# Gated recurrence: both directions of a head in one level product

## The diff under test

The loop runs over four heads instead of eight groups. At a level one query tile and one key tile of 512 columns hold both directions: the halves that the forward direction doesn't use belong to the backward one. So a level has one product (key tile against query tile) and one masked copy for both directions, with one mask for both; the diagonal product takes the sum of both keys, which GpSimd adds; the value product takes one score tile per head. A level's two tiles are written by two GpSimd subtractions over the two running sums, each with two directions in its access pattern, and there are two pairs of such tiles. The keys replace the gates in place. The value product of a head is placed one step into the next head, and weight splits, gate tiles, scans, transposes and state updates have new places in the loops of each engine.

```diff
+    for n in range(5):
         w = 1 << n
         same = (row // (2 * w)) == (col // (2 * w))
-        parts[f"lvf{n}"] = (same & (row % (2 * w) < w) & (col % (2 * w) >= w)).astype(np.float32)
-        parts[f"lvb{n}"] = (same & (row % (2 * w) >= w) & (col % (2 * w) < w)).astype(np.float32)
+        parts[f"lv{n}"] = (same & ((row // w) != (col // w))).astype(np.float32)
...
-        G_KEY = (ar(27), tile(cmp_bias, 3))
-        G_SUM = (ar(28), acc[:, :])
-        G_X = (ar(29), ar(30), tile(sq, 0), tile(sq, 2))
-        N_X = len(G_X)
-        G_END = ar(31)
+        SUM_AT = (27, 29)
+        X_QUERY = (ar(31), acc[:, :])
+        X_KEY = (tile(sq, 0), level_keys[:, :])
+        G_END = tile(sq, 2)
...
+        def both_ways(at, apart, n, width):
 
             w = 1 << n
-            v = a.rearrange("p (b w) -> p b w", w=2 * w)
-            left, right = v[:, :, 0:w], v[:, :, w:2 * w]
-            return (right, left) if d == 0 else (left, right)
+            return bass.AP(arena, at, [[32 * S, P], [2 * w, S // (2 * w)], [apart, 2], [width, w]])
+
+        def split_halves(a, n):
+
+            return a.rearrange("p (b h w) -> p b h w", h=2, w=1 << n)
...
         def rec_floor(eng, g):
 
-            if g >= 2:
-                eng.wait_ge(level_mm, 8 * (g - 1))
-            f = ar(FG + 4 * (g % 2) + g // 2)
-            nc.vector.tensor_scalar(G_KEY[g % 2], f, -1.0, 1.0, ALU.mult, ALU.add)
-            if g >= 2:
-                eng.wait_ge(level_diff, 7 * (g - 1))
+            if g >= 4:
+                eng.wait_ge(level_diff, 2 * LEVELS * (g // 2 - 1))
+            f = key_of(g)
+            nc.vector.tensor_scalar(sum_of(g), f, 1e-19, None, ALU.max)
+            nc.vector.tensor_scalar(f, f, -1.0, 1.0, ALU.mult, ALU.add).then_inc(floor_out, 1)
...
+        def diagonal_keys(eng, h):
+
+            eng.wait_ge(floor_out, 2 * h + 2)
+            if h:
+                eng.wait_ge(level_mm, 8 * h - 1)
+            nc.gpsimd.tensor_tensor(X_KEY[0], key_of(2 * h), key_of(2 * h + 1), ALU.add).then_inc(diag_keys, 1)
+
+        def level_sub(eng, h, n):
+
             if n == 0:
-                eng.wait_ge(sum_out, g + 1)
-            if e >= N_X:
-                g0, n0 = divmod(e - N_X, LEVELS)
-                eng.wait_ge(level_mm, 8 * g0 + n0 + 2)
-            w = 1 << n
-            s = G_SUM[g % 2].rearrange("p (b w) -> p b w", w=2 * w)
-            mid_at = w - 1 if g % 2 == 0 else w
-            nc.gpsimd.tensor_tensor(G_X[e % N_X].rearrange("p (b w) -> p b w", w=2 * w), s,
-                                    s[:, :, mid_at:mid_at + 1].to_broadcast([P, S // (2 * w), 2 * w]),
-                                    ALU.subtract).then_inc(level_diff, 1)
-
-        def level_exps(eng, g, n):
-            e = LEVELS * g + n
-            eng.wait_ge(level_diff, e + 1)
-            for half, sign in zip(halves(G_X[e % N_X], n, g % 2), (1.0, -1.0)):
-                ins = nc.scalar.activation(half, half, ACT.Exp, scale=sign)
-            ins.then_inc(level_exp, 1)
-
-        def level_mul(eng, g, n):
-            e = LEVELS * g + n
-            eng.wait_ge(level_exp, e + 1)
-            for half, by in zip(halves(G_X[e % N_X], n, g % 2), (ar(QH + g // 2), G_KEY[g % 2])):
-                other = halves(by, n, g % 2)[0 if by is not G_KEY[g % 2] else 1]
-                ins = nc.vector.tensor_tensor(half, half, other, ALU.mult)
-            ins.then_inc(level_in, 1)
+                eng.wait_ge(sum_out, 2 * h + 2)
+            if 8 * h + n:
+                eng.wait_ge(level_mm, 8 * h + n)
+            w, f = 1 << n, SUM_AT[h % 2] * S
+            b = f + S
+            i = (n + 1) % 2
+            nc.gpsimd.tensor_tensor(split_halves(X_QUERY[i], n), both_ways(b, f + w - b, n, 1),
+                                    both_ways(b + w, f - 1 - b, n, 0), ALU.subtract).then_inc(level_diff, 1)
+            nc.gpsimd.tensor_tensor(split_halves(X_KEY[i], n), both_ways(f, b + w - f, n, 1),
+                                    both_ways(f + w - 1, b + 1 - f, n, 0), ALU.subtract).then_inc(level_diff, 1)
+
+        def level_exps(eng, h, n):
+
+            i = (n + 1) % 2
+            eng.wait_ge(level_diff, 2 * (LEVELS * h + n) + 1)
+            nc.scalar.activation(X_QUERY[i], X_QUERY[i], ACT.Exp)
+            eng.wait_ge(level_diff, 2 * (LEVELS * h + n) + 2)
+            nc.scalar.activation(X_KEY[i], X_KEY[i], ACT.Exp, scale=-1.0).then_inc(level_exp, 1)
+
+        def level_mul(eng, h, n):
+
+            i, w, f = (n + 1) % 2, 1 << n, (FG + h) * S
+            eng.wait_ge(level_exp, LEVELS * h + n + 1)
+            nc.vector.tensor_tensor(X_QUERY[i], X_QUERY[i], ar(QH + h), ALU.mult)
+            k = split_halves(X_KEY[i], n)
+            nc.vector.tensor_tensor(k, k, both_ways(f, 4 * S + w, n, 1), ALU.mult).then_inc(level_in, 1)
 
...
+        def block_keep(eng, h, i):
+
+            eng.wait_ge(level_mm, 8 * h + i + 1)
+            eng.wait_ge(level_out, DVE_LEVELS * (h + 1))
+            w = 1 << (i - 1)
+            src = bank[i % 2][:, :].rearrange("p (c t) -> p c t", t=P)
+            dst = G_SCORE[h % 2].rearrange("p (c t) -> p c t", t=P)
+            for at in range(0, P, w):
+                other = at + w if at % (2 * w) == 0 else at - w
+                keys, qs = slice(at, at + w), slice(other, other + w)
                 ins = nc.scalar.activation(dst[keys, :, qs], src[keys, :, qs], ACT.Copy)
             ins.then_inc(level_act, 1)
...
+        def level_scores(eng, h, i):
+
+            at = 8 * h + i
             if i:
-                eng.wait_ge(level_in, LEVELS * g + i)
+                eng.wait_ge(level_in, LEVELS * h + i)
             else:
-                eng.wait_ge(floor_out, g + 1)
+                eng.wait_ge(diag_keys, h + 1)
             if at >= 2:
                 level_kept(eng, at - 2)
+            keys, qs = X_KEY[i % 2], X_QUERY[i % 2] if i else ar(QH + h)
             for c in range(TT):
                 cs = slice(c * P, (c + 1) * P)
-                keys, qs = (G_X[(LEVELS * g + i - 1) % N_X],) * 2 if i else (G_KEY[g % 2], ar(QH + g // 2))
-                last = nc.tensor.matmul(bank[at % 2][:, cs], keys[:, cs], qs[:, cs], start=True, stop=True)
+                last = nc.tensor.matmul(bank[i % 2][:, cs], keys[:, cs], qs[:, cs], start=True, stop=True)
             last.then_inc(level_mm, 1)
...
+            eng.wait_ge(level_out, DVE_LEVELS * (h + 1))
+            eng.wait_ge(level_act, 2 * h + 2)
             eng.wait_ge(states_out, 2 * h + 2)
             if h:
                 eng.wait_ge(rec_rb, h)
             for c in range(TT):
                 cs = slice(c * P, (c + 1) * P)
-                terms = [(ar(VR + c)[:, h * P:(h + 1) * P], G_SCORE[d][:, cs]) for d in range(2)]
+                terms = [(ar(VR + c)[:, h * P:(h + 1) * P], G_SCORE[h % 2][:, cs])]
...
             eng.dma_start(rb[:, :], A["consts"][:, c0:c0 + 2 * S]).then_inc(carry_in, 16)
-            for g in range(8):
+            for h in range(4):
+                diagonal_keys(eng, h)
                 for n in range(LEVELS):
-                    if (g, n) == (0, N_X - 1):
+                    level_sub(eng, h, n)
+                    if (h, n) == (0, 1):
                         eng.wait_ge(pv_mm, N_GQA)
-                    level_sub(eng, g, n)
-                    if n == (1 if g else N_X - 1):
-                        rec_end_diff(eng, g)
+                    if n in (1, 3):
+                        rec_end_diff(eng, 2 * h + n // 2)
             in_parts(eng, "g7")
             eng.wait_ge(mem_k_stored, 16)
...
 
-            for g in range(8):
+            for h in range(4):
                 for i in range(8):
-                    level_scores(eng, g, i)
-                    if i == 4:
-                        rec_turn_keys(eng, g)
-                    if i == 6:
-                        rec_updates(eng, g)
-                    features(f"{('ga', 'gr')[i // 4]}{g}", ks=range(2 * (i % 4), 2 * (i % 4) + 2))
-                    if i in (2, 4, 6, 7):
-                        att_branch(g, (2, 4, 6, 7).index(i))
-                    if i == 5 and g and g % 2 == 0:
-                        rec_total(eng, g // 2 - 1)
-                if g % 2:
-                    rec_values(eng, g // 2)
+                    level_scores(eng, h, i)
+                    if i in (3, 5):
+                        rec_turn_keys(eng, 2 * h + i // 5)
+                    if i in (4, 6):
+                        rec_updates(eng, 2 * h + i // 6)
+                    m = 2 * h + i // 4
+                    features(f"{('ga', 'gr')[i // 2 % 2]}{m}", ks=range(4 * (i % 2), 4 * (i % 2) + 4))
+                    att_branch(m, i % 4)
+                    if i == 0 and h:
+                        rec_values(eng, h - 1)
+                    if i == 3 and h:
+                        rec_total(eng, h - 1)
+            rec_values(eng, 3)
 
...
 
-            for g in range(8):
+            def gate_rec(m):
+
+                if m:
```

(204 more changed lines are left out.)

## The computation

```python
def gla_chunkwise(q, k, log_f, v):       # S_t = diag(f_t) S_{t-1} + k_t v_t^T, k_t = 1 - f_t, o_t = S_t^T q_t
    ...
        b = jnp.cumsum(gc, axis=2)
        o_inter = jnp.einsum('bhtk,bhkv->bhtv', qc * jnp.exp(b), state)
        decay = jnp.exp(jnp.where(incl, b[:, :, :, None, :] - b[:, :, None, :, :], -jnp.inf))
        scores = jnp.einsum('bhtk,bhtsk->bhts', qc, decay * kc[:, :, None, :, :])
        o_intra = jnp.einsum('bhts,bhsv->bhtv', scores, vc)
        ...
    o_f = gla_chunkwise(qh, k_f, lf_f, vh)
    o_b = gla_chunkwise(qh[:, ::-1], k_b[:, ::-1], lf_b[:, ::-1], vh[:, ::-1])[:, ::-1]
    o = o_f + o_b
    o = (o * lax.rsqrt(jnp.mean(o * o, axis=-1, keepdims=True) + NORM_EPS) * hg_norm)
    o = o.reshape(B, S, HG_VW) * jax.nn.silu(g_r)
    merged = jax.nn.sigmoid(gate_r) * (o @ w_br_rec) + jax.nn.sigmoid(gate_a) * y_att
```

## Baseline

| what | us |
|---|---|
| median of 3 runs (lowest, highest) | 1781.56 (1779.45, 1783.88) |
| span of the profiled execution | 1781.0 |
| PE (matmul) busy | 1730.8 (97%) |
| DVE busy | 951.6 (53%) |
| ACT busy | 698.4 (39%) |
| POOL busy | 205.1 (12%) |
| DMA, mean | 85 GB/s |

### Its profile

The page is one execution under the profiler, slowest core; times in us unless marked ns, Lnnn a source line. Parts: engine busy times, 40 slices in busy tenths (PEclk is TensorE's granted clock), DMA queues, the critical chain, the costliest instruction groups (busy, mean ns, idle before and its releaser), DMA issues.

```text
span 1781.0 us, 20994 instructions
## 1 busy us (share of the span) xinstructions
PE 1730.8 (97%) x8107; PEld 1371.6 (77%) x8107; DVE 951.6 (53%) x1709; ACT 698.4 (39%) x1267; POOL 205.1 (12%) x168
## 2 busy tenths in 40 slices
PE   8989999999999999999999999999999999999998
PEld 5558788667888888877788787775887888887887
DVE  4455566444463333357555777665544655556334
ACT  3233344744333322344464555542333422223234
POOL 3242100002000000020000333320200200000000
PEclk9999999999999999999999999999999999999999
DMA  6243202132433323323221111113220232222221
GB/s 193 75 134 95 95 25 74 52 111 73 127 95 96 99 92 105 104 73 106 72 68 52 36 60 36 60 57 141 92 90 24 86 102 96 95 95 95 95 95 48
DMA packets 122372, 152.24 MB, mean 85 GB/s; under 512 B 8827, under 2 KB 110609, under 8 KB 121762
## 3 DMA queue, kind: packets, MB, share of 16 engines
q1 hardware_dynamic: 119986, 140.19, 24.4%
q0 software_dynamic: 2288, 10.71, 1.7%
HBM read 144.90 MB, written 6.00 MB: 85 GB/s over the span
## 4 chain that ended last, share of the span: by engine, by line
PE 90%; DVE 5%; ACT 2%; issue 1%; DMA 1%; POOL 0%; DVEq 0%; ACTq 0%; POOLq 0%
PE bank L1981 50%; PE bank L2015 16%; PE bank L1261 2%; PE bank L1679 2%; PE bank L2237 2%; PE bank L2356 2%; PE bank L2234 1%; PE bank L1212 1%; PE bank L2329 1%; PE bank L774 1%; PE bank L1124 1%; PE bank L1129 1%; PE bank L1713 1%; PE bank L2112 1%; PE bank L2040 1%
## 5 line engine op out<-in xcount | busy, mean ns | idle before, releaser
L1981 PE MATMUL bank<-act_high,w_high 128*128 128x512 f32 x1360 | 552.1, 406 | 8.5 <-DVE act_low L965 2.6
L1981 PE MATMUL bank<-act_high,w_low 128*128 128x512 f32 x1360 | 532.2, 391 | 0.0
L1981 PE MATMUL bank<-act_low,w_high 128*128 128x512 f32 x1360 | 531.2, 391 | 0.0
L643 ACT ACTIVATE w_high<-ring 128x1024 fp32r<-128x1024 f32 x222 | 234.3, 1056 | 672.2 <-PE bank L1981 458.4
L667 DVE TENSOR_TENSOR w_low<-ring,w_high 128x1024 fp32r<-128x1024 f32 x202 | 257.2, 1274 | 220.4 <-ACT w_high L643 220.4
L1981 PEld LDWEIGHTS bank<-act_high,w_high 128*128 128x128 f32 x1360 | 256.2, 188 | 70.2 <-issue 14.6
L1981 PEld LDWEIGHTS bank<-act_high,w_low 128*128 128x128 f32 x1360 | 256.0, 188 | 55.3
L1981 PEld LDWEIGHTS bank<-act_low,w_high 128*128 128x128 f32 x1360 | 256.4, 189 | 51.8 <-issue 4.4
L2015 PE MATMUL bank<-act_high,w_high 128*128 128x512 f32 x416 | 162.1, 390 | 2.3 <-DVE arena L3263 1.2
L2015 PE MATMUL bank<-act_high,w_low 128*128 128x512 f32 x416 | 161.9, 389 | 0.0
L2015 PE MATMUL bank<-act_low,w_high 128*128 128x512 f32 x416 | 161.9, 389 | 0.0
(11 more groups left out here) (372 smaller groups left out, 2230.3 us busy)
## 6 DMA issues: line engine op xcount, KB each, us to landing
ring<-in_ffn_w SPq DMA_DIRECT2D x32, 1024.0 KB, 5.3
ring<-in_w_in SPq DMA_DIRECT2D x28, 1024.0 KB, 5.1
ring<-in_w_up SPq DMA_DIRECT2D x22, 1024.0 KB, 5.0
ring<-in_w_down SPq DMA_DIRECT2D x11, 1024.0 KB, 4.8
ring<-in_w_mem_kv SPq DMA_DIRECT2D x8, 1024.0 KB, 5.3
ring<-in_cmp_w SPq DMA_DIRECT2D x4, 1024.0 KB, 7.8
ring<-in_w_out SPq DMA_DIRECT2D x4, 1024.0 KB, 5.6
ring<-in_w_mix_out SPq DMA_DIRECT2D x4, 1024.0 KB, 5.2
```

Source lines behind the costliest of these rows:

```text
L643: nc.scalar.activation(part(w_high, name), raw_part(name), ACT.Copy).then_inc(w_rounded, 1)
L1981: last = nc.tensor.matmul(b[0:rows, :], w[:, k, 0:rows], a, start=k == 0 and n == 0, stop=k == KT - 1 and n == 2)
```

## Expected

The prediction took TensorE to bound the stretch of level products: 28.5 us of level products plus 3.6 us of value products, together 32 us, less 4 us of waits, gives 28 us gained and 1753 us, range 1743 to 1769.

## On the chip

Change in run time: -1.6%.

The changed kernel takes 1753.98 us (median of 4 runs, 1753.14 to 1756.59) against 1781.4 us before: a ratio of 0.9842, 95% interval 0.9823 to 0.986, a gain of 27.4 us. The profiled executions span 1751.3 and 1781.0 us.

The account below looks back on a forecast made before the run.

Parts of the forecast that it names:

- 32 level products of 0.89 us: TensorE's gated recurrence: both directions share a product, so 32 of 64 level products go, 28.5 us removed.
- a shorter value product: TensorE's value products: each drops 8 of 28 instructions, 4 x 0.89 = 3.6 us removed.
- 4 us back to waits: Level loop: two buffer pairs and queueing behind gate tiles and weight splits cost some waits, 4 us taken off the gain.
- 16 pairs of attention matmuls: TensorE's stretch: two attention matmuls hold 0.86 us, counted 16 times as 13.8 of 171.6 us.
- 24 us of the stretch: TensorE's stretch of at least 195.4 us: about 24 us left beside 171.6 us for transposes, state updates and waits.
- TensorE is the limit: Stretch of level products between gate projections and attention-branch products: TensorE limits it, 171.6 of at least 195.4 us priced.
- all 32 us are on the path that sets the end: TensorE's stretch: the removed level and value product work, together 32 us, all counts toward the kernel's end.
- the pieces that the prediction priced: TensorE's stretch: level products 57.0, projection pieces 88.3, attention matmuls 13.8 and value products 12.5 us, together 171.6 us.
- VectorE's lighter load: VectorE and ScalarE also get less: fewer, wider multiplies and half of the masked copies; no gain in us given.
- a shorter ring of tiles: Level buffers: four become two pairs; a level takes about 5.5 us, within two TensorE steps of about 5 us.
- the feared slow loop through one pair of tiles: Level loop past 13 us per buffer pair, 32 steps over 6.5 us each, kernel 1795 us; chance of slower 0.05.
- two multiplies of 512 columns for four of 256: VectorE's level multiplies: two of 512 columns replace four of 256 that took about 0.6 us each.

## Looking back

### Why the time was right and the reason only half right

**The main cause.** Two engines held the old stretch almost equally, TensorE and VectorE, and the change cuts the work of both. Three versions of the old kernel show it: with TensorE's level products halved it took 1778.12 us (ratio 0.9983 to the old kernel beside it); with VectorE's level multiplies and copies halved 1778.0 us (0.9975); with both 1763.17 us (0.9887). The effects alone add to 0.42%, together they give 1.13%. The same from the other end: with TensorE's 28.5 us put back into the new kernel it took 1772.42 us, with VectorE's old level work put back 1773.39 us, against 1753.98. Either engine's old work takes two thirds of the gain away.

**The time was right, in part by luck.** The prediction took off 32 level products of 0.89 us and a shorter value product, 32 us, and gave 4 us back to waits: 28 us, 1753 us. TensorE's busy time in the stretch fell by 32.4 us (200.6 to 168.2), its idle time rose by 2.7 us, and the kernel took 1753.98 us. The chain's 0.89 us per level product was the right price, as it leaves out the overlap that the records of single matmuls hold. It was luck that this sum became the gain: it holds only because the change also took 16.7 us off VectorE, and the sum needed none of that. One count was wrong without harm to the forecast. The prediction counted 16 pairs of attention matmuls and left 24 us of the stretch for transposes, state updates and waits; the trace has 64 such matmuls, 32 pairs of 0.86 us, so some 10 us were left.

**The step that failed: "TensorE is the limit", and all 32 us are on the path that sets the end.** That was read from a chain that is mostly TensorE and from a stretch in which TensorE is busy 97%. With half of each level product left out, 28.5 us of its work, and all else as before, the old kernel got only 3 us faster. TensorE's idle time rose from 6.4 to 22.5 us, in waits for VectorE's multiplies; its busy time fell by 19.7 us only, and its mean granted clock fell from 0.99 to 0.96. The old kernel's own chain of waits had a sign of it. Behind the pieces that the prediction priced it leaves TensorE for 13.7 us (1068.46 to 1082.18), although TensorE is busy most of that time (start, us held, what):

```profile
1069.17 0.73 ACT arena L2682
1070.46 1.04 ACT w_high L643
1072.95 0.67 DVE strips L1695
...
1081.44 0.69 DVE arena L1569
1082.73 1.39 PE bank L1981 x6
```

VectorE was busy 152.75 of 207 us, which looks like slack. But its order is fixed, and the old loop bunches the extra work of a group (one head and direction: gate multiply, floors, a weight split, end multiplies, a scan) into the first five steps behind the diagonal product; at the next groups' starts VectorE waited 18.1 us in all for the diagonal product. An engine that is busy three quarters of the time was thus the next limit, 3 us below the first. The prediction named VectorE's lighter load as a side effect; it was a condition of the gain. That bunching, rather than VectorE's total alone, makes the limit is read from the old order and was not run alone.

**Where the 4 us were placed: queues in front of the level products, behind a shorter ring of tiles.** The size was near (2.7 us more idle time), the place was wrong. TensorE waited 0.7 us at the level products, and a level step took 5.5 us (177.3 / 32), so the feared slow loop through one pair of tiles, with steps of over 6.5 us, did not come. TensorE instead waited 8.9 us for the attention bank, once per head, since VectorE's gate multiply stood behind a level's copy and two end multiplies. Put ahead of them, it left 1.4 us of that wait and 3.0 us at the level products, and the kernel took 1746.65 us. VectorE itself waited 22.9 us for the exponentials of the level tiles (18.7 us before); whether a third pair of tiles would shorten that was not run.

**The price of the multiplies.** The lighter VectorE was priced as two multiplies of 512 columns for four of 256. A multiply of 512 columns takes 0.68 us alone but averaged 0.85 to 1.11 us, because GpSimd's subtractions run beside it. With these subtractions over half the columns the multiplies averaged 0.68 to 0.83 us and the kernel took 1740.71 us, 13 us below the change. VectorE's real relief was 16.7 us of busy time, where some 26 us follow from undisturbed durations (20 masked copies of 0.74 us, 4 diagonal copies of 0.69 us, and about 8 us in the multiplies, 56 times two of 0.41 us against one of 0.68).

**What stays open.** By the ratios the change gave 1.58%, about 28 us, and the cuts of both engines' work in the old order 1.13%, about 20 us. By the chain's price 3.6 us of the rest are the shorter value product. The remaining 4 us or so are put down to four passes instead of eight, the new order and the moved value product, which weren't run apart; and as those cuts took more off VectorE than the change does, this remainder is no clean measure of them. How much of the waits' cost is the wait itself and how much the lower clock behind it was not separated by a run either.

### What to carry to other kernels

When an engine is busy 97% of a stretch, ask what the next engine would allow before counting a cut of the first as gain: a run with that work simply left out shows it (here 3 us for 28.5). Read the whole chain of waits for it, and not only the pieces on the busiest engine. A change that merges two halves of a computation often lightens several engines at once, and its worth may lie in exactly that. After such a change look at each bank or tile that one engine empties for another, and move that operation to the front of its step.

### What the runs showed of the hardware

**VectorE's two-tensor multiplies stretch beside GpSimd.** VectorE's timeline in the new kernel (start, us, engine, line, op, operands), level multiplies and one masked copy:

```profile
1059.02 1.56 DVE L1658 TENSOR_TENSOR sq<-sq,arena 128x512 f32<-128x512 f32 x1
1060.51 0.72 DVE L1710 COPY_PREDICATED strips<-const_sb,bank 128x512 f32<-128x512 uint32 x1
...
1068.79 0.68 DVE L1656 TENSOR_TENSOR arena<-arena 128x512 f32<-128x512 f32 x1
```

and GpSimd's beside it:

```profile
1058.51 1.52 POOL L1641 TENSOR_TENSOR level_keys<-arena 128x512 f32<-128x512 f32 x1
1061.88 1.39 POOL L1639 TENSOR_TENSOR arena<-arena 128x512 f32<-128x512 f32 x1 [1.85 <-PE bank L1695]
```

The multiply that began at 1059.02 overlaps the subtraction of 1058.51 to 1060.03 and took 1.56 us; the one at 1068.79, with no subtraction beside it, 0.68 us. With the subtractions over half the columns the first multiply of a level in one pair of tiles fell from 1041 to 684 ns on average. The Trainium skill's GPSIMD Engine Reference, section Key points, says that GpSimd shares its SBUF interfaces with VectorE and contends with VectorE instructions that have two SBUF inputs. The trace agrees: these multiplies read two SBUF tensors.

**A wait of TensorE can be followed by a stretch at a lower clock.** In the old kernel with halved level products, by stretches of 5 us (from:to, length, PE busy, granted clock, DMA share, GB/s):

```profile
1075.00:1080.00 5.00, 4.90 (x22) 1.00 0.00 0
1080.00:1085.00 5.00, 1.71 (x7) 0.73 0.63 210
1085.00:1090.00 5.00, 5.00 (x16) 0.58 0.00 0
1090.00:1095.00 5.00, 5.00 (x29) 1.00 0.00 0
```

TensorE was busy 1.71 of 5 us, and the next 5 us ran at a mean of 0.58, for the most part at the lower of its two levels, 1.2 GHz instead of 2.4, with 16 matmuls where the following stretch has 29. Removed work that turns into waits can so cost more than the waits themselves: in this run TensorE's idle time rose by 16.1 us, and the matmuls that were left took about 9 us longer. The Trainium skill's page TensorE: Matmul & The Clock Gate, Part 1, says that the clock depends on how busy TensorE has been; these rows agree.
